# Loading the first activations in four token tiles instead of three

### Which function is being tuned?

```python
h = rmsnorm(x, norm_mix[0])            # x: tokens x 2048
z = h @ w_in
b, c, u = z[..., :1536], z[..., 1536:3072], z[..., 3072:4608]
qm = z[..., 4608:]                     # 4 memory heads of 128
ext = concatenate([conv_prev, c * u], axis=1)
conv = sum(w_conv[k] * ext[:, k:k + t] for k in range(3))
tok = b * conv
out = concatenate([tok, cross_attention(qm, mk, mv)], axis=-1) @ w_out
```

### What was edited?

x is loaded in tiles of 300, 300, 300 and 292 tokens, and `l0_first` works through these four; later channels keep their three tiles. The conv helpers take a tile's bounds and its buffer instead of an index. The second weight now waits for the first tile of x as well, and the eighth and ninth wait for the third tile of four where they waited for the second of three.

```diff
--- before.py
+++ after.py
@@ -21,6 +21,7 @@
 PQD = 8
 TA = [(0, 400), (400, 800), (800, TOK)]
 TB = [(HALO, 400), (400, 800), (800, TOK)]
+TX = [(0, 300), (300, 600), (600, 900), (900, TOK)]
 T1 = [(136, 488), (488, 840), (840, TOK)]
 TF = [(136, 536), (536, 936), (936, TOK)]
 
@@ -730,12 +731,12 @@
 
     def start(_):
         DMA("sp", [(gvec[:], gvec_d.rearrange("p (a b) -> p a b", a=7))], [], ["gvec"], "gvec")
-        xload(TA[0][0], TA[0][1], 4)
+        xload(TX[0][0], TX[0][1], 4)
         P.op("dve", lambda e: e.memset(onesb[:], 1.0), w=["onesb"])
         DMA("sp", [(convw[:], convw_d.rearrange("p (a b) -> p a b", a=12))], [], ["convw"], "convw")
         DMA("sp", [(sT.ap, sconv.rearrange("p (a b) -> p a b", a=12))], [], sT.r(), "sT")
-        xload(TA[1][0], TA[1][1], 4)
-        xload(TA[2][0], TA[2][1], 4)
+        for a, b in TX[1:]:
+            xload(a, b, 4)
         DMA("sp", [(sinks[:], sinks_d[:, :])], [], ["sinks"], "sinks")
 
     item(start)
@@ -754,11 +755,12 @@
         Wc = [s.view((16, 128)) for s in slots[4:7]]
 
         def norm(ti):
-            nm = Norm(xT, 0, bigA, TA[ti][0], TA[ti][1], sqf)
+            nm = Norm(xT, 0, bigA, TX[ti][0], TX[ti][1], sqf)
             side.extend([lambda c=c: nm.stat(c) for c in range(16)] + [lambda: nm.root(next_rr())] + [lambda c=c: nm.apply(c) for c in range(16)])
 
         def qm(ti):
-            a, b = TB[ti]
+            a, b = TX[ti]
+            a = max(a, HALO)
             for h in range(4):
                 W = Wq[h]
                 bt, br = bank()
@@ -769,14 +771,15 @@
         norm(0)
         run_side(len(side))
         P.op("dve", lambda e: e.memset(CUX.ap[:, 0:2], 0.0), w=CUX.r((0, 2)))
-        for ti in range(3):
-            if ti < 2:
+        for ti in range(4):
+            if ti < 3:
                 norm(ti + 1)
             qm(ti)
             run_side(len(side))
-            conv_c(0, ti, Wc[0])
-            conv_u(0, ti, Wc[1])
-            conv_b(0, ti, Wc[2])
+            Y = Yb[ti % 3]
+            conv_c(0, TX[ti], Wc[0])
+            conv_u(0, TX[ti], Y, Wc[1])
+            conv_b(0, TX[ti], Y, Wc[2])
 
     def late_consts(_):
         ACTF(nsink[:], sinks[:], AF.Copy, ["sinks"], ["nsink"], scale=-1.0)
@@ -789,53 +792,51 @@
     sst = CUX.ap[:, 1162:1202].rearrange("p (s k) -> p s k", s=4)
     sres = CUX.r((1162, 1202))
 
-    def conv_c(ci, ti, W):
-        a, b = TA[ti]
+    def conv_c(ci, tile, W):
+        a, b = tile
         n = b - a
         npr = min(b, SAMP) - a
-        if ti == 0:
+        if a == 0:
             cp("dve", sst[:, :, 0:2], sT.ap[:, ci, :].rearrange("p (s k) -> p s k", s=4), sT.r(ci), sres)
         bt, br = bank()
         group(bt[:, 0:n], br, 16, lambda kc: W.ap[:, kc, :], lambda kc: bigA.ap[:, kc, a:b], lambda kc: W.r() + bigA.r(kc, (a, b)))
         cp("act", CUX.ap[:, 2 + a:2 + a + npr], bt[:, 0:npr], [br], CUX.r((2 + a, 2 + a + npr)))
-        if ti == 2:
+        if b == TOK:
             cp("act", sst[:, :, 2:10], bt[:, npr:n].rearrange("p (s k) -> p s k", s=4), [br], sres)
 
-    def conv_u(ci, ti, W):
-        a, b = TA[ti]
+    def conv_u(ci, tile, Y, W):
+        a, b = tile
         n = b - a
         npr = min(b, SAMP) - a
-        Y = Yb[ti]
         bt, br = bank()
         group(bt[:, 0:n], br, 16, lambda kc: W.ap[:, kc, :], lambda kc: bigA.ap[:, kc, a:b], lambda kc: W.r() + bigA.r(kc, (a, b)))
         c_ = CUX.ap[:, 2 + a:2 + a + npr]
         TT("dve", c_, c_, bt[:, 0:npr], ALU.mult, CUX.r((2 + a, 2 + a + npr)) + [br], CUX.r((2 + a, 2 + a + npr)))
         ny = npr
-        if ti == 2:
+        if b == TOK:
             TT("dve", sst[:, :, 2:10], sst[:, :, 2:10], bt[:, npr:n].rearrange("p (s k) -> p s k", s=4), ALU.mult, sres + [br], sres)
-            ny = 400
+            ny = npr + 40
         yr = Y.r((0, ny))
         ACTF(Y.ap[:, 0:ny], CUX.ap[:, a:a + ny], AF.Copy, CUX.r((a, a + ny)) + ["convw"], yr, scale=convw[:, ci, 0:1])
         for kk in (1, 2):
             STT(Y.ap[:, 0:ny], CUX.ap[:, a + kk:a + kk + ny], convw[:, ci, kk:kk + 1], Y.ap[:, 0:ny], ALU.mult, ALU.add,
                 CUX.r((a + kk, a + kk + ny)) + yr + ["convw"], yr)
-        if ti == 2:
+        if b == TOK:
             cp("dve", oconvT.ap[:, ci, 0:2], CUX.ap[:, 1160:1162], CUX.r((1160, 1162)), oconvT.r(ci))
             cp("dve", oconvT.ap[:, ci, 2:10].rearrange("p (s k) -> p s k", s=4), sst[:, :, 8:10], sres, oconvT.r(ci))
 
-    def conv_b(ci, ti, W):
-        a, b = TA[ti]
+    def conv_b(ci, tile, Y, W):
+        a, b = tile
         n = b - a
         npr = min(b, SAMP) - a
-        Y = Yb[ti]
-        yr = Y.r((0, npr if ti < 2 else 400))
-        a2_ = TB[ti][0]
+        yr = Y.r((0, npr if b < TOK else SAMP - a + 40))
+        a2_ = max(a, HALO)
         o = a2_ - a
         bt, br = bank()
         group(bt[:, 0:b - a2_], br, 16, lambda kc: W.ap[:, kc, :], lambda kc: bigA.ap[:, kc, a2_:b], lambda kc: W.r() + bigA.r(kc, (a2_, b)))
         TT("dve", bigB.ap[:, ci, a2_:a + npr], Y.ap[:, o:npr], bt[:, 0:npr - o], ALU.mult, yr + [br], bigB.r(ci, (a2_, a + npr)))
-        if ti == 2:
-            TT("dve", bigB.ap[:, ci, SAMP:TOK].rearrange("p (s k) -> p s k", s=4), ysamp(Y),
+        if b == TOK:
+            TT("dve", bigB.ap[:, ci, SAMP:TOK].rearrange("p (s k) -> p s k", s=4), ysamp(Y, npr),
                bt[:, npr:n].rearrange("p (s k) -> p s k", s=4), ALU.mult, yr + [br], bigB.r(ci, (SAMP, TOK)))
 
     def conv_part(ci, part, pool="c"):
@@ -845,7 +846,10 @@
         def comp(slots):
             W = slots[0].view((16, 128))
             for ti in range(3):
-                fn(ci, ti, W)
+                if part:
+                    fn(ci, TA[ti], Yb[ti], W)
+                else:
+                    fn(ci, TA[ti], W)
         shp = (16, 128)
         item(comp, [(("p", pool, shp), src)], name="conv%d_%d" % (ci, part))
 
@@ -853,8 +857,8 @@
         for part in range(3):
             conv_part(ci, part)
 
-    def ysamp(Y):
-        full = Y.reg.t[:, (Y.off + 362 * 4) // 2:(Y.off + 402 * 4) // 2].bitcast(F32)
+    def ysamp(Y, n):
+        full = Y.reg.t[:, (Y.off + (n + 2) * 4) // 2:(Y.off + (n + 42) * 4) // 2].bitcast(F32)
         return full.rearrange("p (s k) -> p s k", s=4)[:, :, 0:8]
 
     mstg = [0]
@@ -1214,7 +1218,7 @@
             v = s.view(shp)
             if len(shp) == 2:
                 src = src.rearrange("p (a b) -> p a b", a=shp[0])
-            DMA("pool", [(v.ap, src)], xT.r((12, 16), TA[0] if qi < 7 else TA[1]) if 2 <= qi < 9 else [], v.r(), s.key)
+            DMA("pool", [(v.ap, src)], xT.r((12, 16), TX[0] if qi < 7 else TX[2]) if 1 <= qi < 9 else [], v.r(), s.key)
             s.free = user
             given[user].append(s)
             qi += 1
```

### What does the profiler show before the change?

The page is one execution under the profiler, slowest core; times in us unless marked ns, Lnnn a source line. Parts: engine busy times, 40 slices in busy tenths (PEclk is TensorE's granted clock), DMA queues, the critical chain, the costliest instruction groups (busy, mean ns, idle before and its releaser), DMA issues.

```text
span 3037.2 us, 51278 instructions; the slowest of 8 cores (3024.9 to 3037.2 us)
## 1 busy us (share of the span) xinstructions
PE 2941.6 (97%) x18996; PEld 1790.9 (59%) x18996; DVE 984.3 (32%) x2032; ACT 538.3 (18%) x1405; POOL 464.5 (15%) x694
## 2 busy tenths in 40 slices
PE   6999999999999999999999998899999999999998
PEld 2555655555556555555555654556666666666665
DVE  2423434441311302213125266753313131212216
ACT  3213202200001010000023356632000000000003
POOL 0013301000010000000000387830000000010000
PEclk9999999999999999999999998999999999999999
DMA  8474437234165272531612331273443426263423
GB/s 193 79 123 70 73 57 124 43 70 88 36 107 96 34 139 42 84 69 24 111 34 52 66 61 19 37 118 65 77 82 55 87 36 118 42 110 58 84 50 115
DMA packets 78689, 229.60 MB, mean 76 GB/s; under 512 B 9536, under 2 KB 26464, under 8 KB 78432
## 3 DMA queue, kind: packets, MB, share of 16 engines
q0 software_dynamic: 58320, 200.11, 38.6%
q1 hardware_dynamic: 20128, 26.22, 2.8%
HBM read 415.24 MB, written 12.12 MB: 141 GB/s over the span
## 4 chain that ended last, share of the span: by engine, by line
PE 90%; POOL 3%; DVE 2%; issue 2%; DMA 2%; ACT 1%; DVEq 0%; SPq 0%; ACTq 0%; POOLq 0%
PE bank L380 90%; POOL sb_rc L392 2%; ACT sb_rc L386 1%; DVE sb_st L551 1%; DMA sb_ra<-w_out_b 1%; DMA sb_rx<-xe 1%; PE bank L383 1%; DMA sb_rc<-cmk 0%; DVE sb_st L389 0%; DVE sb_rx L389 0%; ACT sb_rn L386 0%; DVE sb_rx L395 0%; DVE sb_rb L395 0%; DVEq L116 0%; DVE sb_st L412 0%
## 5 line engine op out<-in xcount | busy, mean ns | idle before, releaser
L380 PE MATMUL bank<-sb_ra,sb_rs 128*128 128x352 bf16 (+2 forms) x5168 | 969.7, 324 | 3.0 <-DVE sb_ra L395 2.1
L380 PE MATMUL bank<-sb_rb,sb_rs 128*128 128x392 bf16 (+3 forms) x4080 | 749.0, 325 | 5.4 <-DVE sb_rb L395 3.1
L380 PEld LDWEIGHTS bank<-sb_ra,sb_rs 128*128 128x128 bf16 x5168 | 502.3, 98 | 322.7 <-issue 21.1
L389 DVE TENSOR_TENSOR sb_rx<-sb_rx,bank 128x352 f32<-128x352 f32 (+3 forms) x768 | 415.9, 543 | 430.8 <-PE bank L380 421.3
L380 PEld LDWEIGHTS bank<-sb_rb,sb_rs 128*128 128x128 bf16 x4080 | 394.6, 98 | 260.6 <-issue 13.3
L386 ACT ACTIVATE sb_rc<-bank 128x352 f32<-128x352 f32 (+7 forms) x364 | 167.4, 460 | 1883.9 <-PE bank L380 1864.1
L380 PE MATMUL bank<-sb_rb,sb_rc 128*128 128x392 bf16 (+4 forms) x2672 | 499.5, 325 | 0.0
L380 PEld LDWEIGHTS bank<-sb_rb,sb_rc 128*128 128x128 bf16 x2672 | 261.0, 98 | 171.2
L380 PE MATMUL bank<-sb_ra,sb_rc 128*128 128x352 bf16 (+2 forms) x1792 | 352.6, 319 | 0.0
L389 DVE TENSOR_TENSOR sb_ra<-sb_rc,bank 128x392 bf16<-128x392 f32 (+1 forms) x132 | 74.7, 566 | 630.1 <-PE bank L380 615.5
L389 DVE TENSOR_TENSOR sb_rb<-sb_rc,bank 128x352 bf16<-128x352 f32 (+4 forms) x180 | 90.5, 505 | 573.2 <-PE bank L380 571.2
(11 more groups left out here) (94 smaller groups left out, 1333.3 us busy)
## 6 DMA issues: line engine op xcount, KB each, us to landing
sb_rs<-w_up POOLq DMA_DIRECT2D x59, 512.0 KB, 7.1
sb_rc<-w_gate POOLq DMA_DIRECT2D x39, 512.0 KB, 14.7
sb_rs<-conv_w_in POOLq DMA_DIRECT2D x36, 512.0 KB, 7.0
sb_rs<-w_down POOLq DMA_DIRECT2D x36, 512.0 KB, 5.1
sb_rc<-w_down POOLq DMA_DIRECT2D x29, 512.0 KB, 5.1
sb_rs<-w_gate POOLq DMA_DIRECT2D x23, 512.0 KB, 9.8
sb_rc<-w_up POOLq DMA_DIRECT2D x22, 512.0 KB, 17.3
sb_rb<-w_gate POOLq DMA_DIRECT2D x21, 512.0 KB, 7.8
```

What stands on the lines that cost most here:

```text
L380: P.op("pe", lambda e: e.matmul(out, lhsT=lhsT, rhs=rhs, start=start, stop=stop), r=r, w=w)
L389: P.op(eng, lambda e: e.tensor_tensor(out=out, in0=in0, in1=in1, op=op), r=r, w=w)
```

### How fast was the old version?

| what | us |
|---|---|
| time, median of 3 runs (lowest, highest) | 3039.29 (3037.62, 3039.62) |
| the profiled execution's own time | 3039.47 |
| its span on the slowest core | 3037.2 |
| TensorE busy | 2941.6 (97%) |
| VectorE busy | 984.3 (32%) |
| ScalarE busy | 538.3 (18%) |
| GpSimd busy | 464.5 (15%) |

### What was predicted before the run?

The first 110 us were taken as bound by the DMA engines until about 66 us, then TensorE; minus 7, plus 3, plus 2, plus about 0.5 to 2 was given as about minus 1.8 us: 3037.5 us, range 3033 to 3042 us.

### Faster or slower?

Run time went up by 0.64%.

The kernel with four tiles takes 3058.26 us against 3038.45 us for the kernel before in the same session: a ratio of 1.0064, 95% interval 1.0045 to 1.0084. It is slower by 0.6%, where no change was forecast. The ratios here leave out disturbed executions, which the quoted medians include.

The account below looks back on a forecast made before the run.

Parts of the forecast that it names:

- about 0.7 us at each of three tile changes: Channel 0: applies, about 7.1 us per 300 tokens, outlast the three conv groups hiding them, 6 us; plus 2 us in all.
- The first tile 6 us earlier: Transfers at the start: smaller first tile, one weight less beside it, landing near 17.5 us instead of about 23.5 us.
- The second tile: Its load competes with six weights instead of five, landing at 42 to 45 us; TensorE waits: plus 1 to 3 us.
- The third woven norm: Norms woven into queries: TensorE idles 4 us waiting for squares in each of three norms instead of two; plus 3 us.
- minus 7, plus 3, plus 2, plus 0.5 to 2: Start of the kernel: earlier first tile and shorter first query group, woven norms, tile changes, second tile; given as minus 1.8 us.
- The rival: Six weights take the engines first, second tile 6 us later than thought, TensorE waits: about 3044 us; slower by over 0.2%: 0.09.

### Why was the prediction wrong?

**The main cause.** Tiles of 300 tokens end in the middle of a block in which the kernel tracks who wrote what. Two of the three tile borders, 300 and 900, cut a 16-byte block of the normed x in two, and the first conv group of a tile then waits, matmul by matmul, for the next tile's applies, which it doesn't read. The change took 3058.26 us against 3038.45; with the normed x tracked in blocks of 8 bytes and nothing else altered it took 3044.38 us, and with tiles cut at 304, 600 and 904 tokens, on block borders, 3041.69 us, within 0.2% of before. The border at 600 tokens is the control inside the trace: 600 tokens are 75 whole blocks, and there the group ran in 2.03 us without a wait.

**The step that failed: "about 0.7 us at each of three tile changes".** The prediction let the three conv groups hide the next tile's applies and charged only for what sticks out. That takes for granted that the groups are free to run beside the applies. At two tile changes they were not. On the slowest core the first tile's c group ends at 59.60 us, where it would have ended 2.03 us after the norm's last matmul at 50.92: 6.7 us lost. u and b then took 6.44 us instead of 4.24, 2.2 us more. The third tile lost 6.5 us (from the norm's end at 99.19 to u at 107.72) and 2.1 us in the same way. Together that is 17.5 us, where 1.4 us had been put down for these two. With the normed x tracked in blocks of 8 bytes, and so without those waits, channel 1 started 14.4 us earlier in the median of the cores. Core 7, on which the 17.5 us are counted, had started it 1.9 us behind the median; and where the groups were free the term itself appeared: the two query groups behind the first tile's conv groups, which wait for their own applies, took 4.90 us instead of 4.24 on the slowest core of that run. That is the 0.7 us: its size was right, what it took for granted was not.

**What the wait does to the clock.** A matmul every 0.44 us left a mean granted clock of 0.66 over that stretch and 0.65 over the next, which mixes the two levels of 1.2 and 2.4 GHz, and the 32 matmuls behind it ran in 6.44 us instead of 4.24; after them it was 1.00 again. A wait on TensorE was paid for once more behind it, here about 2 us each time. The Trainium skill, "TensorE: Matmul & The Clock Gate", Part 1, says that a gate lets the array run at full or at half rate by how busy it has been recently; the trace agrees, with 0.66 while the matmuls crawled and 1.00 again only behind the 32 matmuls that followed them closely.

**The first tile 6 us earlier: right, and of no use in the change.** The prediction had the first tile there near 17.5 us, from the price of its transfers; the last quarter landed at 17.4 us in the median of the cores, against 23.2 us before. But the squares of that tile and the weights that wait for it were held up until the second tile's quarters had landed, because the borders at 300 and 900 tokens also cut a 32-byte block of x, and in program order the second tile's load is the last writer of the shared block. So the weights started at 27.30 us on the slowest core, later than the 23.85 us before; and SyncE issued each quarter of the second tile only when the same quarter of the first had landed, and the fourth's behind the third's (19.6 us of waits for x, none before). With x tracked in blocks of 16 bytes and nothing else altered the weights started at 17.9 us. That alone was worth little: the kernel took 3055.19 us.

**The second tile: right in kind, and undersized.** The prediction had TensorE wait 1 to 3 us for the second tile's last quarter, which six weights now compete with. In the change itself this wait did not occur, since the false wait let the second tile load ahead of the weights (26.3 us). In the kernels without shared blocks it landed at 45.1 to 45.6 us, at the late end of the forecast 42 to 45 us, and TensorE wanted it at about 40 us instead of 41.5; it waited 5.6 us with tiles cut at 304, 600 and 904 and 6.8 us with both finer blocks (medians over the cores 6.0 and 6.8). The c group behind the wait ran at half the clock (4.05 us for 16 matmuls instead of about 2.0, granted clock 0.50). The wait and the slow group take back what the early start won: with both finer blocks the first query group started 6.8 us earlier than before, and channel 1 0.7 us earlier (1.0 us with the other tiles, 108.8 against 109.8 us).

**The third woven norm: wrong, to the good side.** TensorE's idle time before the norm's matmuls was 4.6 us a norm before and put at 4 us after, with three norms instead of two: plus 3 us. It was 1.6 us in each of the three on the slowest core (1.00 us and about 0.6 us), 4.9 us in all against 9.2: minus 4 us. In the kernels with sound borders this pays for most of what the longer wait for the second tile costs beyond its forecast. That these kernels end near the forecast is therefore in part luck, two errors of opposite sign.

**The sum itself.** Its own terms do not give its result: minus 7, plus 3, plus 2, plus 0.5 to 2 is minus 1.5 to 0, not minus 1.8, and the wait for the second tile went in with 0.5 to 2 us where the working had 1 to 3. Nor does the working of the applies give the 0.7 us: 7.1 against 6 us leaves 1.1. Neither slip comes near the 20 us.

**The rival was the wrong one.** The way to the slower side was the second tile landing 6 us later than forecast and TensorE standing for it, 3044 us. In the kernels without shared blocks TensorE does stand for it about as long, with the tile hardly late, but that only cancels the early start; in the change it does not happen. The waits that cost the 20 us stood in no transfer and in no row of the trace of before, but in the block sizes of two buffers, to be read beside the new tile borders.

**What stays open.** Of the 18.9 us between the two profiled spans, 16.1 are lost before channel 1 starts. The others come up in the 2,900 us behind it, where the program is the same; on their slowest cores the two kernels without shared blocks also lose 3.6 and 5.0 us there against before. Which of it is chance from one execution to the next, and which the shifted start, no run here separates.

### What carries over to other kernels?

When a tile size changes, multiply each new border by the bytes of an element and divide by the block in which dependencies are tracked, for every buffer that the tiles cut: 300 tokens gave half a block in the buffers of x and of the normed x, 304 gave none. (The same border also cut a block of `bigB`, which was tracked in 16 bytes throughout; the kernel that made only the other two finer shows no cost of it.) In a trace a shared block looks like a reader paced by a writer of other data, here matmuls at the 0.44 us of the applies; a border that happens to be aligned shows the undisturbed time beside it. And an early first transfer is worth only what the second leaves of it: with the DMA engines full until about 65 us, 6 us gained on the first tile came back as 5.6 and 6.8 us of waiting for the next in the two kernels without shared blocks.

### What did the runs show of the hardware?

The rows of the transfers of x could be shortened from 1,600 to 1,200 bytes for little: on the queue that carries it, 30.3% of the engines' 140 us for 12.00 MB before is 2.5% per MB, 28.6% for 10.93 MB after is 2.6%. Packet by packet on the slowest cores, 1,600 bytes took 93 ns in the mean before and 1,200 bytes 71 ns after, 58 and 59 ns per 1,000 bytes. The clock's part was larger than its stretches suggest: in the change, two spells of matmuls 0.44 us apart were each followed by 32 matmuls that took 2.1 to 2.2 us longer than the same ones elsewhere.
